# A two-layer hybrid encoder with 64 experts: expert weights without bf16 copies, deeper buffers in the norms

### What does this kernel compute?

```python
D_MODEL, SEQ, DEPTH, N_EXPERTS, D_EXPERT = 1024, 2048, 2, 64, 512

def reference(x, ...):
    h = x
    for l in range(DEPTH):
        h = h + hybrid_mixer(rmsnorm(h, norm_mix_g[l]), ...)      # q,k,v,u,gates = xn @ w_in; dilated attention
                                                                  # and pooling, gated, then @ w_out
        h = h + hierarchical_moe(rmsnorm(h, norm_ffn_g[l]), ...)  # top-1 group of 8, top-2 experts in it
    return rmsnorm(h, norm_final_g)

def expert_block(args):          # blocks of up to 128 rows of one expert
    xb, e = args
    h = jax.nn.silu(xb @ w_gate_e[e]) * (xb @ w_up_e[e])
    return h @ w_down_e[e]
```

### What was edited?

No expert is copied; every main block loads its weights from f32. Three of the 16 weight loads that stood after the last store to xt_scr are issued at the gate's 13th row tile instead. The norms get eight residual buffers and four buffers for expert outputs, are loaded four tiles ahead, and SP issues the store to hB_scr before the next load rather than after it. Some semaphores are merged (wr into wpa, pscale into cf, the two of mg), and those of hB_scr and the output become nst.

```diff
-CASTX = [ex for ex in range(64) if ex % 4 == 1]
+NHX, NYT = 8, 4
...
-    hx = [at("hx%d" % i, [128, D], F32, N0 + 4096 * i) for i in range(4)]
-    yt = [at("yt%d" % i, [128, 2, D], BF16, N0 + 16384 + 4096 * i) for i in range(3)]
+    hx = [at("hx%d" % i, [128, D], F32, (N0 if i < 4 else A0 + 76288 - 16384) + 4096 * i) for i in range(NHX)]
+    yt = [at("yt%d" % i, [128, 2, D], BF16, (N0 + 16384 if i < 3 else A0 + 24576 - 12288) + 4096 * i) for i in range(NYT)]
...
-    NCOPY = 3 * len(CASTX)
-    COPY_N, COPY_G0, COPY_G1, COPY_MIX = 6, 12, 18, 24
...
-    def pool_copy(e, l, i):
-        if i >= 2:
-            e.wait_ge(sem("wc%d" % ((i - 2) % 3)), 16 * (l * len(range((i - 2) % 3, NCOPY, 3)) + (i - 2) // 3 + 1))
-        pieces = lambda ap: ap.rearrange("p (k n) -> (p k) n", n=1024)
-        e.dma_start(out=pieces(wc_d[i]), in_=pieces(weight_rows(l, CASTX[i // 3], i % 3))).then_inc(sem("wc%d" % (i % 3)), 16)
...
@@ pool_mixer @@
-        for i in range(COPY_N):
-            pool_copy(e, l, i)
         steps_done(e, l, ("v", 0, len(value_tiles(0)) - 1))
         pool_wq(e, l, 2)
-        for i in range(COPY_N, COPY_G1):
-            pool_copy(e, l, i)
...
@@ pool_gate @@
             e.tensor_copy(out=xtb_of(tt)[:], in_=xf2[tt % 2][:]).then_inc(sem("xtok"), 1)
-            n = NCOPY - COPY_MIX
-            for i in range(COPY_MIX + tt * n // NT, COPY_MIX + (tt + 1) * n // NT):
-                pool_copy(e, l, i)
+            if tt == 12:
+
+                e.wait_ge(sem("gate_g1"), (l + 1) * 32)
+                for m in range(3):
+                    pool_weight(e, l, m // 3, m % 3)
...
@@ pool_weight @@
-            src = weight_rows(l, n, j) if n not in CASTX else wc_d[3 * CASTX.index(n) + j]
-            e.dma_start(out=wslot[k][:], in_=src).then_inc(sem("ws%d" % k), 16)
+            e.dma_start(out=wslot[k][:], in_=weight_rows(l, n, j)).then_inc(sem("ws%d" % k), 16)
...
@@ pool_assign @@
-        for k in range(3):
-            e.wait_ge(sem("wc%d" % k), 16 * (l + 1) * len(range(k, NCOPY, 3)))
-        for m in range(NPRE):
+        for m in range(3, NPRE):
             pool_weight(e, l, m // 3, m % 3)
...
@@ sp_hx @@
-        if tt >= 4:
-            e.wait_ge(sem("ob" if n == 2 else "xnb"), tt - 3 if n == 2 else n * NT + tt - 3)
+        if tt >= NHX:
+            e.wait_ge(sem("ob" if n == 2 else "xnb"), tt - NHX + 1 if n == 2 else n * NT + tt - NHX + 1)
             if n == 1:
-                e.wait_ge(sem("hb%d" % (tt % 4)), 16 * (tt // 4))
+                e.wait_ge(sem("nst%d" % (tt % NHX)), 16 * (tt // NHX))
...
@@ sp_mixer @@
-        for tt in range(3):
+        for tt in range(NYT):
             sp_hx(e, l, tt)
         for tt in range(NT):
-            if tt + 3 < NT:
-                sp_hx(e, l, tt + 3)
             if l == 1:
                 e.wait_ge(sem("comb"), 2 * tt + 2)
-                e.dma_start(out=hB_d[tt * 128:(tt + 1) * 128, :], in_=hx[tt % 4][:]).then_inc(sem("hb%d" % (tt % 4)), 16)
+                e.dma_start(out=hB_d[tt * 128:(tt + 1) * 128, :], in_=hx[tt % NHX][:]).then_inc(sem("nst%d" % (tt % NHX)), 16)
+            if tt + NYT < NT:
+                sp_hx(e, l, tt + NYT)
```

More of the change, by code:

```diff
@@ L157, in build @@
     og_d = dt("og_scr", [2, S_, OW], kind="Internal")
-    wc_d = dt("wc_scr", [3 * len(CASTX), 128, 4096], BF16, kind="Internal")
     out_d = dt("out", [S_, D], kind="ExternalOutput")
@@ L357, in yt_loaded @@
     def yt_loaded(n, tt):
-        return 16 * ((n - 1) * len(range(tt % 3, NT, 3)) + tt // 3 + 1)
+        return 16 * ((n - 1) * len(range(tt % NYT, NT, NYT)) + tt // NYT + 1)
     def pe_ysum(e, n, tt):
-        e.wait_ge(sem("yt%d" % (tt % 3)), yt_loaded(n, tt))
+        e.wait_ge(sem("yt%d" % (tt % NYT)), yt_loaded(n, tt))
         if tt >= 2:
@@ L367, in pe_ysum @@
             for k in range(2):
-                t = e.matmul(out=B[2 * (tt % 2) + nh][:], lhsT=identb[:], rhs=yt[tt % 3][:, k, nh * 512:(nh + 1) * 512],
+                t = e.matmul(out=B[2 * (tt % 2) + nh][:], lhsT=identb[:], rhs=yt[tt % NYT][:, k, nh * 512:(nh + 1) * 512],
                              start=(k == 0), stop=(k == 1))
@@ L493, in pe_logits @@
         if tt == 0:
-            e.wait_ge(sem("wr"), 16 * (l + 1))
+            e.wait_ge(sem("wpa"), 48 * (l + 1))
         for c in range(8):
@@ L558, in pe_gate @@
                 if n == 0:
-                    e.wait_ge(sem("wpa"), 32 * (l + 1))
+                    e.wait_ge(sem("wpa"), 48 * (l + 1))
                     e.wait_ge(sem("wpp"), 16 * (l + 1))
@@ L675, in act_square @@
         if n == 0:
-            e.wait_ge(sem("hx%d" % (tt % 4)), 16 * (tt // 4 + 1))
+            e.wait_ge(sem("hx%d" % (tt % NHX)), 16 * (tt // NHX + 1))
         else:
@@ L680, in act_square @@
             e.wait_ge(sem("ssq"), n * NT + tt - 1)
-        e.activation(out=junk[tt % 2][:], in_=hx[tt % 4][:], func=AF.Square, scale=0.03125,
+        e.activation(out=junk[tt % 2][:], in_=hx[tt % NHX][:], func=AF.Square, scale=0.03125,
                      accum_out=ssq[:, tt:tt + 1]).then_inc(sem("ssq"), 1)
@@ L746, in act_mixer @@
             act_step(e, l, st)
-        e.wait_ge(sem("pscale"), 16)
+        e.wait_ge(sem("cf"), 32)
         for gi in range(3):
@@ L868, in dve_comb @@
     def dve_comb(e, n, tt):
-        e.wait_ge(sem("hx%d" % (tt % 4)), 16 * (n * 4 + tt // 4 + 1))
+        e.wait_ge(sem("hx%d" % (tt % NHX)), 16 * (n * 2 + tt // NHX + 1))
         e.wait_ge(sem("ysum"), (n - 1) * NT + tt + 1)
         for nh in range(2):
-            hsl = hx[tt % 4][:, nh * 512:(nh + 1) * 512]
+            hsl = hx[tt % NHX][:, nh * 512:(nh + 1) * 512]
             e.tensor_tensor(out=hsl, in0=hsl, in1=B[2 * (tt % 2) + nh][:], op=ALU.add).then_inc(sem("comb"), 1)
@@ L879, in dve_norm @@
         after_step(e)
-        return e.scalar_tensor_tensor(out=out, in0=hx[tt % 4][:], scalar=rstd[:, tt:tt + 1], in1=gvA[:],
+        return e.scalar_tensor_tensor(out=out, in0=hx[tt % NHX][:], scalar=rstd[:, tt:tt + 1], in1=gvA[:],
                                       op0=ALU.mult, op1=ALU.mult)
@@ L940, in dve_merge @@
         if part == 0:
-            for g in range(2):
-                e.wait_ge(sem("mg%d_%d" % (tb % 2, g)), 16 * (l * 2 + tb // 2 + 1))
+            e.wait_ge(sem("mg%d" % (tb % 2)), 32 * (l * 2 + tb // 2 + 1))
             e.wait_ge(sem("oe"), (l * 3 + 2) * 16 + 4 * tb + 4)
@@ L1039, in dve_mixer @@
         if l == 1:
-            for k in range(4):
-                e.wait_ge(sem("hb%d" % k), 16 * 4)
+            for k in range(NHX):
+                e.wait_ge(sem("nst%d" % k), 16 * 2)
         for gi in range(3):
@@ L1249, in dve_program @@
     def dve_program(e):
-        e.wait_ge(sem("cf"), 16)
+        e.wait_ge(sem("cf"), 32)
         e.memset(eps[:], 1e-6).then_inc(sem("const"), 1)
@@ L1266, in dve_program @@
             if tt >= 2:
-                e.wait_ge(sem("ob%d" % (tt % 2)), 16 * (tt // 2))
+                e.wait_ge(sem("nst%d" % (tt % 2)), 32 + 16 * (tt // 2))
             dve_norm(e, 2, tt, ob[tt % 2][:]).then_inc(sem("ob"), 1)
-    NCOPY = 3 * len(CASTX)
-    COPY_N, COPY_G0, COPY_G1, COPY_MIX = 6, 12, 18, 24
     def weight_rows(l, ex, j):
         return (wg_d, wu_d, wd_d)[j][l, ex].rearrange("(p c) n -> p (c n)", p=128)
-    def pool_copy(e, l, i):
-        if i >= 2:
-            e.wait_ge(sem("wc%d" % ((i - 2) % 3)), 16 * (l * len(range((i - 2) % 3, NCOPY, 3)) + (i - 2) // 3 + 1))
-        pieces = lambda ap: ap.rearrange("p (k n) -> (p k) n", n=1024)
-        e.dma_start(out=pieces(wc_d[i]), in_=pieces(weight_rows(l, CASTX[i // 3], i % 3))).then_inc(sem("wc%d" % (i % 3)), 16)
     def pool_wq(e, l, gi):
@@ L1353, in pool_mixer @@
                         in_=w_pa_d[l][128 * half:128 * half + 128, :].rearrange("(c p) n -> p c n", p=64)).then_inc(sem("wpa"), 16)
-        e.dma_start(out=wr[:], in_=wr_d[l].rearrange("(c p) n -> p c n", p=128)).then_inc(sem("wr"), 16)
+        e.dma_start(out=wr[:], in_=wr_d[l].rearrange("(c p) n -> p c n", p=128)).then_inc(sem("wpa"), 16)
         e.wait_ge(sem("pv"), (l * 3 + 2) * 16)
@@ L1362, in pool_mixer @@
                 pool_pool(e, l, UORDER[2 * k], s)
-                if s % 2 == 0:
-                    pool_copy(e, l, COPY_G1 + 2 * k + s // 2)
         steps_done(e, l, ("u", UORDER[3], 3))
@@ L1370, in pool_mixer @@
         pool_wga(e, l, 1)
-        for i in range(COPY_G1 + 4, COPY_MIX):
-            pool_copy(e, l, i)
     def pool_gate(e, l):
@@ L1474, in sp_hx @@
         rows = slice(tt * 128, (tt + 1) * 128)
-        if tt >= 4:
-            e.wait_ge(sem("ob" if n == 2 else "xnb"), tt - 3 if n == 2 else n * NT + tt - 3)
+        if tt >= NHX:
+            e.wait_ge(sem("ob" if n == 2 else "xnb"), tt - NHX + 1 if n == 2 else n * NT + tt - NHX + 1)
             if n == 1:
-                e.wait_ge(sem("hb%d" % (tt % 4)), 16 * (tt // 4))
-        e.dma_start(out=hx[tt % 4][:], in_=(x_d if n == 0 else hA_d)[rows, :]).then_inc(sem("hx%d" % (tt % 4)), 16)
```

(26 more changed lines are left out.)

### What does the profiler show before the change?

How to read it: one execution, slowest core, us unless ns; L and a number is a source line. 1 busy time by engine, 2 the same in 40 slices (tenths; PEclk the granted TensorE clock), 3 DMA queues, 4 the chain that set the end, 5 groups by cost and what they waited for, 6 DMA issues and landing times.

```text
span 4004.5 us, 60668 instructions; the slowest of 8 cores (3985.8 to 4004.5 us)
## 1 busy us (share of the span) xinstructions
PE 2573.2 (64%) x21802; PEld 1786.0 (45%) x22100; DVE 1133.1 (28%) x2094; ACT 1081.3 (27%) x2123; POOL 1021.2 (26%) x1219
## 2 busy tenths in 40 slices
PE   5954798237666666665369658963466666666653
PEld 3532354236555555554135323532355555555540
DVE  3647453321111111111235474435111111111104
ACT  4644242112111211211235452420222211112112
POOL 0032010125333333331000320101344334333300
PEclk9986898568888788877589869986788888788875
DMA  9993899999999999999699938999999999999977
GB/s 175 127 128 74 121 153 160 142 204 190 206 186 200 193 196 193 195 195 186 171 184 129 134 89 119 158 161 158 187 195 198 191 203 189 201 192 196 196 166 259
DMA packets 208546, 690.93 MB, mean 173 GB/s; under 512 B 63264, under 2 KB 116544, under 8 KB 156032
## 3 DMA queue, kind: packets, MB, share of 16 engines
q0 software_dynamic: 159632, 566.07, 83.7%
q1 hardware_dynamic: 48624, 120.95, 9.7%
HBM read 1473.40 MB, written 201.06 MB: 418 GB/s over the span
## 4 chain that ended last, share of the span: by engine, by line
PE 46%; DMA 21%; another core or an unknown queue 18%; SPq 5%; DVE 4%; issue 4%; ACT 1%; POOLq 0%; POOL 0%; DVEq 0%; ACTq 0%
PE ps_B L652 21%; PE ps_B L627 9%; DMA xt_scr<-xtb 8%; SPq L1500 4%; PE ps_B L528 3%; PE ps_Bx L385 3%; PE ps_Bx L638 2%; DMA ws<-w_gate_e 2%; DMA hB_scr<-hx 2%; DMA wga<-w_in 2%; PE ps_Bx L393 2%; DMA yt<-y_scr 2%; DMA og_scr<-stg 1%; DMA hh<-hB_scr 1%
## 5 line engine op out<-in xcount | busy, mean ns | idle before, releaser
L652 PE MATMUL ps_B<-xeT,ws 128*128 128x128 bf16 x12160 | 924.3, 246 | 531.0 <-DMA ws<-w_up_e 255.0
L652 PEld LDWEIGHTS ps_B<-xeT,ws 128*128 128x128 bf16 x12160 | 875.9, 123 | 620.5 <-issue 606.8
L1244 DVE TENSOR_TENSOR hw<-sil,ps_B 128x512 bf16<-128x512 f32 x190 | 130.7, 688 | 1490.7 <-PE ps_B L652 1490.7
L627 PE MATMUL ps_B<-ws,hw 128*128 128x512 bf16 x1332 | 389.6, 441 | 180.4 <-DMA ws<-w_down_e 155.0
L839 ACT ACTIVATE ye<-ps_B,cws 128x512 bf16<-128x512 f32 x190 | 130.5, 687 | 902.2 <-PE ps_B L627 902.2
L831 ACT ACTIVATE sil<-ps_B 128x512 f32<-128x512 f32 x190 | 113.9, 599 | 757.5 <-PE ps_B L652 757.4
L627 PEld LDWEIGHTS ps_B<-ws,hw 128*128 128x128 bf16 x1520 | 158.5, 111 | 348.3 <-issue 254.8
L1233 DVE TENSOR_SCALAR ye<-ps_B,cws 128x512 bf16<-128x512 f32 x190 | 142.7, 751 | 438.8 <-PE ps_B L627 438.8
L528 PE MATMUL ps_B<-xnT,wga 128*128 128x512 bf16 x1014 | 243.5, 394 | 35.4 <-DMA wga<-w_in 34.9
L1436 POOL DMA_INDIRECT y_scr<-ye,yix x190 | 198.8, 1046 | 246.6 <-DVE ye L1233 160.3
L1412 POOL DMA_INDIRECT xe<-xt_scr,xix x190 | 200.8, 1057 | 115.5 <-DVE xix L1213 56.2
(11 more groups left out here) (192 smaller groups left out, 3306.6 us busy)
## 6 DMA issues: line engine op xcount, KB each, us to landing
ws<-w_gate_e POOLq DMA_DIRECT2D x96, 1024.0 KB, 61.4
ws<-w_up_e POOLq DMA_DIRECT2D x96, 1024.0 KB, 63.8
ws<-w_down_e POOLq DMA_DIRECT2D x96, 1024.0 KB, 64.9
ws<-wc_scr POOLq DMA_DIRECT2D x96, 1024.0 KB, 63.6
wc_scr<-w_gate_e POOLq DMA_DIRECT2D x32, 1024.0 KB, 19.4
wc_scr<-w_up_e POOLq DMA_DIRECT2D x32, 1024.0 KB, 19.3
wc_scr<-w_down_e POOLq DMA_DIRECT2D x32, 1024.0 KB, 19.6
hA_scr<-hh SPq DMA_DIRECT2D x32, 512.0 KB, 32.1
```

Of the source, the lines that this page charges most:

```text
L627: t = e.matmul(out=bank(n + nh)[:], lhsT=hw[i % 2][:, fc * 128:(fc + 1) * 128], rhs=w[:, fc, nh * 512:(nh + 1) * 512], start=(fc == 0), st ...
L652: t = e.matmul(out=bank(n)[:, fc * 128:(fc + 1) * 128], lhsT=w[:, c, fc, :], rhs=xeT[i % 2][:, c, :], start=(c == 0), stop=(c == 7))
L1244: e.tensor_tensor(out=hw[k][:], in0=sil[k][:], in1=bank(up_bank(i) + 1)[:], op=ALU.mult).then_inc(sem("hw"), 1)
```

### How fast was the old version?

| | |
|---|---|
| time, median of 3 (lowest to highest) | 3975.39 us (3968.42 to 3990.68) |
| the profiled execution: its time, its span | 4005.52 us, 4004.5 us |
| busy share of the span: PE, DVE, ACT, POOL | 64%, 28%, 27%, 26% |
| moved by the core's DMA engines | 690.93 MB, mean 173 GB/s |
| copies to wc_scr from w_gate_e, w_up_e, w_down_e | 32 of each, 1024 KB, 19.3 to 19.6 us to landing |
| loads ws<-wc_scr in the expert stages | 96, 1024 KB, 63.6 us to landing |
| loads ws<-w_gate_e, w_up_e, w_down_e | 96 of each, 1024 KB, 61.4 to 64.9 us to landing |

### Did it help?

Run time stayed within half a per cent, up by 0.49%.

The changed kernel takes 3987.95 us (median) against 3977.41 us: a ratio of 1.0049, 95% interval 1.0027 to 1.0071. It is slower by about half a per cent, where 3905 us were forecast.

The account below looks back on a forecast made before the run. The expert stage was taken as bound by its DMA engines, and the gate without copies by PE. 3975 + 298 - 336 - 35 = 3902 us; predicted 3905 us, 8 in 10 between 3835 and 3980.

Parts of the forecast that it names:

- mixers, gates and early loads: Both layers outside the expert loads: removing 96 copies and moving three loads ahead saves 168 us a layer, 336 in both.
- the gates: Gate stages: without copies, gate weights land sooner and PE sets the pace, saving about 30 and 80 us a layer.
- The forecast's own way of ending slower: Mixers and gates return only half, another wait lying close behind the delayed stores: about 4070 us; slower given 0.10.
- The price in the expert stage: Expert stages: 96 loads read f32 instead of copies, each 3.1 us longer, all on the path: about +298 us.
- The mixers: Mixers: the 27 us store ending the scatter to og_scr and stores queued before it shorten, about 25 and 15 us a layer.
- The wait of 40 us for the gate weights: Gate: without the copies' traffic these weights could land in under 10 us, saving about 30 us a layer.
- PE was to set the pace: Gate's second half: without waits for xt_scr stores, PE's remaining work ends near 700 us, not 781: about 80 us a layer.
- The early loads: Before the gate's end: three weight loads moved ahead give at most 18 us a layer.
- The norms' term: Middle norm: eight buffers remove each reload's 6 to 8 us wait for its buffer's store, saving about 35 us.

### Why was the prediction wrong?

The forecast was 3905 us: +298 us in the expert stages, -336 us from mixers, gates and early loads, -35 us from the norms. The kernel took 3987.95 us, 1.0049 times (1.0027 to 1.0071) the time before.

**The main cause.** Reading f32 in place of the bf16 copies costs about as much as making the copies cost. With the copies still made but never read, the kernel took 4303.9 us against 4005.52 us on the same chip, 1.0735 times (1.0717 to 1.0754), or +294 us, 146 and 147 us in the two expert stages. With the copies also left out the span of the median core falls by 263 us, and with three weight loads of a layer moved ahead of the gate's end by 42 us more, to 3992.7 us, against 3997.0 us for the kernel before. By the stage lengths the eight residual buffers then change the sum by about 3 us. The work was moved from mixers and gates, where other engines soon set the pace, into the one stage that waits for transfers all the time. Two terms of the forecast failed: the gates gave 155 us where 220 were forecast, and the norms nothing where 35 were; 29 us in the expert stages that were not forecast made up for a part. The forecast's own way of ending slower, that mixers and gates return only half, did not come: they returned 236 of 300 us.

**The price in the expert stage was right.** It was read from two windows of 4 us: 176 GB/s written while f32 matrices pass, 365 while the copies pass, so 6.0 and 2.9 us for a matrix of 1.05 MB, and 96 x 3.1 = 298 us. With the copies made but not read it measured 294 us. In bytes read, 176 GB/s written from f32 is 352 GB/s, close to the 365 of bf16: the rates differ as the bytes read do. The Trainium skill ("HBM Reference", section "Specifications (TRN2)") gives about 358 GB/s for each of two cores that stream from one memory domain. The two rates here, 352 and 365, lie on either side of it; no run here tells that limit from one of the DMA engines themselves.

**The mixers were right.** Some 40 us a layer were forecast from the stores to og_scr that the merge waited for. Leaving out the copies alone gave 47 us in the first layer and 34 us in the second.

**The gates were over-estimated, by about 65 us in the two layers together.** The step that failed has two parts, 110 us a layer together; 80 and 75 us were measured.

- The wait of 40 us for the gate weights was to fall under 10. It fell to 22 to 24 us with no copy in flight, and beside them the weights of the next quarters, the output projection (2 MB, landing in 23.5 us) and residual rows are under way, which is the likely reason; that was not tried by itself. Among the transfers issued between 340 and 400 us in the changed kernel are these (count, KB each, median us to landing):

```profile
wga<-w_in POOLq DMA_DIRECT2D x6, 512.0 KB, 17.6
hh<-x SPq DMA_DIRECT2D x4, 512.0 KB, 11.6
wo<-w_out POOLq DMA_DIRECT2D x1, 2048.0 KB, 23.5
```

  A delayed transfer was taken to be fast as soon as the known disturber is gone; what else is issued with it was not looked at.

- PE was to set the pace once the stores no longer did, and it does: it is busy 49.74 of 50 us, and the chain from 386 to 649 us is PE for the most part. But that is 263 us, where the forecast had about 246 (454 to 700 us), since it took what was left of the work at the full stage's rate and counted nothing for the drain of the last tiles, in which PE is busy 35.35 of 50 us (busy PE, PEld, DVE, ACT, POOL; PE clock; DMA share; GB/s):

```profile
600.00:650.00 50.00, 35.35 (x190) 26.12 (x192) 16.89 (x30) 8.25 (x17) 6.79 (x8) 0.83 0.55 132
```

**The early loads were right.** 18 us a layer were forecast, 22 and 21 us measured. The expert stages also came out 13 and 16 us a layer shorter without copies, which was not forecast.

**The norms' term was wrong, by some 38 us.** It held that the middle norm's tiles wait 6 to 8 us each for the store of their buffer, and that eight buffers take about 35 us off. The store's wait does leave the chain. But behind it lies a loop of engines of almost the same length: PE sums a tile's expert outputs, DVE adds them to the residual, ACT and DVE normalise, PE transposes. In the changed kernel's chain the normalisations of successive tiles start at these times (start us, length us):

```profile
1944.41 1.30 DVE xnb L879
1950.14 1.30 DVE xnb L879
1955.87 1.29 DVE xnb L879
...
2031.76 1.30 DVE xnb L879
2040.90 1.29 DVE xnb L879
2048.88 1.30 DVE xnb L879
```

Early tiles follow at 5.5 to 5.9 us, and later ones, with a projection step in PE's order between them, at 6 to 9 us, but for one step of 13.3 us. The kernel before took 6 to 9 us for nearly every tile. So the 16 normalisations, from the first to the last, take the median core 107.4 us, where they took 112.5 us without the copies and with four buffers, and 113.0 us in the kernel before: 5 us, not 35. The stage of the second mixer with its norm goes from 436.6 to 432.9 us, and the last norm from 97.8 to 93.9 us. Against these 8 us stands a loss that the forecast did not see. Eight buffers let SP issue eight loads at the start without waiting, 4 MB in place of 2, and the wait for the first projection's weights lasts 46.47 us in place of 35.23; the first mixer is 10.5 us longer. With the extra first loads held back, in a kernel that still makes the copies, this wait fell from 47.38 to 38.47 us and the first mixer from 417.1 to 405.6 us. Added alone to the kernel before, the buffers measured 0.999 (0.9973 to 1.0006), and 0.9953 (0.9934 to 0.9972) when the extra first loads were held back. So with a held start the buffers are worth some 18 us there, about half of the 35 that were forecast; the norms' own 5 and 4 us do not explain all of that, and the rest was not traced.

**What stays open.** The stages of the median cores add up to about no change (-4 us without the norm buffers, some +3 us from these, part of it compared across two chips). The measured time, which is that of the slowest core, is 0.27 to 0.71% above before, 10 to 30 us; the median of the twelve executions of 3981 to 3990 us is 8 us above. Neither was traced to a stage. Leaving out the copies also takes away POOL's own waits for them, of which one of 20.77 us in the first gate and one of 22.00 us in the second were on the chain of the kernel before; nothing was run that separates these from the copies' traffic.

### What carries over to other kernels?

Before moving traffic between stages, ask for each stage which engine is next behind the transfers: bandwidth freed in a stage that other engines then bound is worth only the waits that it takes off the chain (here 263 us for 96 copies), while the transfer time added to a stage with a DMA share of 1 was paid in full (294 us for 96 loads, 298 by their rates). When a wait is to be removed, price the chain that remains, from the same tiles' other instructions, and not the wait that goes. A deeper ring of buffers also issues more at once at its start, so look at what else must land first there.

### What was not expected?

Here a cast load cost about as much as its source bytes: in the expert stage f32 matrices arrived at 172 to 176 GB/s written and bf16 ones at 365, although both write the same 1 MB. With the copies the mixers' 132 KB stores to og_scr took a median of 20.8 us to land and the gates' 256 KB stores to xt_scr 32.8 us; in the kernel that only leaves out the copies and loads f32, 1.7 and 3.1 us. The DMA share in the middle of the first gate was 0.97 with them and 0.23 in the changed kernel.
